# Two pages of each key unit gathered by GpSimd, and two query tiles moved into the tail of the compression

### What does this kernel compute?

```python
(..., n_q, n_cmp, n_slc, n_win, n_gate, m_gate) = split_cols(h @ lw['w_in'])
...
qn = rms_norm(n_q.reshape(B, T, G, P, DH), lw['q_norm']) * (DH ** -0.5)
...
def compressed_keys(cmp_kv, lw):
    kc = rms_norm(compress(cmp_kv[:, :, 0], lw['phi_k'], lw['cmp_pe'][0]), lw['k_norm'][0])
    vc = compress(cmp_kv[:, :, 1], lw['phi_v'], lw['cmp_pe'][1])
...
# sample rows: 8 sequences, each with 8 cached pages of 128 rows found through page_table
phys = page_table[b_idx, jp // bpp] * bpp + jp % bpp
past = pool_blocks[phys, :, :, g_idx]
s = jnp.einsum('bqgpd,bgqkd->bgpqk', q, kg)
```

### What was edited?

Two query tiles are projected inside the compression block, one ahead of the sums over the head and one behind them; the query block then begins with its third tile. The sums write other PSUM banks (4 to 7), and the small transposes of the values go to bank 4. In the sample attention, GpSimd gathers two pages of every paged unit up to unit 31, and SyncE loads two; from unit 32 on nothing changes.

```diff
+                w = open_slab(pe, "nq0")
+
+                def query_tile(i):
+                    proj_T(pe, ("nq", i), lambda k: w[:, k, i * P:(i + 1) * P], hT)
+
+                pe.wait_ge(sem("ct_sum"), 2 * (CTN - 1))
+                query_tile(0)
                 for i in range(2):
                     pe.wait_ge(sem("kc_sq"), i + 1)
                     for half in range(2):
-                        last = pe.matmul(pair[2 - i][:, half, 0:272], blk, SQ3[i][:, half * 272:(half + 1) * 272],
+                        last = pe.matmul(pair[2 + i][:, half, 0:272], blk, SQ3[i][:, half * 272:(half + 1) * 272],
                                          start=True, stop=True)
                     last.then_inc(sem("kc_ssum"), 1)
+                query_tile(1)
+                pe.wait_ge(sem("kc_ms"), 1)
                 for gp in range(2):
-                    last = pe.transpose(bank[6][0:NCP, gp * P:(gp + 1) * P], VC[:, NKC + gp * NCP:NKC + (gp + 1) * NCP],
+                    last = pe.transpose(bank[4][0:NCP, gp * P:(gp + 1) * P], VC[:, NKC + gp * NCP:NKC + (gp + 1) * NCP],
                                         ident)
...
                 for q in range(len(chain) + 3):
-                    if q < len(chain):
+                    if 2 <= q < len(chain):
                         proj(q)
                     if 1 <= q < len(chain) + 1:
                         sums(q - 1)
...
+        def pool_pages(n):
+
+            return 0 if not paged[n] else 2 if n < NKU + NUR else 1
...
                     if paged[n]:
-                        for i in range(3 if n < NKU + NUR else 2):
+                        for i in range(2):
                             load_page(sp, n, i)
...
-                    if n < NKU:
-                        _, t, bh = kunits[n]
-                        col = 16 + (4 * bh + 3) * NPG + t
-                    else:
-                        b, part = vunits[n - NKU]
-                        col = 80 + b * NPG + 4 * part + 3
-                    pool.indirect_dma_start(UR[n % NUR][:, 3, :], None, rows,
-                                            bass.IndirectOffsetOnAxis(gather[:, col:col + 1], 0)
-                                            ).then_inc(sem(POOLQ[n % NUR][0]), 16)
+                    for i in range(4 - pool_pages(n), 4):
+                        if n < NKU:
+                            _, t, bh = kunits[n]
+                            col = 16 + (4 * bh + i) * NPG + t
+                        else:
+                            b, part = vunits[n - NKU]
+                            col = 80 + b * NPG + 4 * part + i
+                        pool.indirect_dma_start(UR[n % NUR][:, i, :], None, rows,
+                                                bass.IndirectOffsetOnAxis(gather[:, col:col + 1], 0)
+                                                ).then_inc(sem(POOLQ[n % NUR][0]), 16)
```

More of the change, by code:

```diff
@@ L1701, in _ @@
                 act.wait_ge(sem("vc_turned"), 1)
-                own(act.activation(VCP[0:NCP, :], bank[6][0:NCP, 0:2 * P], ACT.Copy))
+                own(act.activation(VCP[0:NCP, :], bank[4][0:NCP, 0:2 * P], ACT.Copy))
             @block.vector
@@ L1746, in _ @@
                     dve.wait_ge(sem("kc_ssum"), i + 1)
-                    dve.tensor_scalar(SQ3[i].rearrange("p (a b) -> p a b", a=2), pair[2 - i][:, :, 0:272], 1.0 / DH, EPS,
+                    dve.tensor_scalar(SQ3[i].rearrange("p (a b) -> p a b", a=2), pair[2 + i][:, :, 0:272], 1.0 / DH, EPS,
                                       ALU.mult, ALU.add).then_inc(sem("kc_ms"), 1)
@@ L2252, in build, with hw_transfers @@
         POOLQ = [(f"cr_in{i}", 16 * 2 * (CTN - 1)) for i in range(2)] + [(f"unit_pool{i}", 0) for i in range(2, NUR)]
-        usp = [SPQ[n % NUR][1] + 16 * sum(3 if x else 1 for x in paged[n % NUR:n + 1:NUR]) for n in range(NKU + NVU)]
-        upool = [POOLQ[n % NUR][1] + 16 * sum(paged[n % NUR:n + 1:NUR]) for n in range(NKU + NVU)]
+        def pool_pages(n):
+            return 0 if not paged[n] else 2 if n < NKU + NUR else 1
+        def hw_transfers(n):
+            return 4 - pool_pages(n) if paged[n] else 1
+        usp = [SPQ[n % NUR][1] + 16 * sum(hw_transfers(x) for x in range(n % NUR, n + 1, NUR)) for n in range(NKU + NVU)]
+        upool = [POOLQ[n % NUR][1] + 16 * sum(pool_pages(x) for x in range(n % NUR, n + 1, NUR)) for n in range(NKU + NVU)]
         def wait_slot(eng, n):
```

### What does the profiler show before the change?

The page is one execution under the profiler, slowest core; times in us unless marked ns, Lnnn a source line. Parts: engine busy times, 40 slices in busy tenths (PEclk is TensorE's granted clock), DMA queues, the critical chain, the costliest instruction groups (busy, mean ns, idle before and its releaser), DMA issues. The chain is left out here.

```text
span 3801.6 us, 47446 instructions
## 1 busy us (share of the span) xinstructions
PE 3500.4 (92%) x17962; PEld 2719.8 (72%) x17962; DVE 1856.3 (49%) x3945; ACT 780.3 (21%) x1594; POOL 285.5 (8%) x396
## 2 busy tenths in 40 slices
PE   6999899889879998999988998989897799999999
PEld 5766765645548887888867677657555588878887
DVE  4714614547435553555565155145573455445555
ACT  2312313136310001000032132231463000010000
POOL 0000012014310000000000000110243100000000
PEclk9999989889889999999989999889899899999999
DMA  4120264130362221222132103531304523312231
GB/s 146 46 69 26 71 171 152 56 126 9 91 210 77 79 88 67 89 78 95 39 104 69 67 28 108 152 120 45 134 1 132 168 89 89 89 45 89 78 102 54
DMA packets 222178, 337.00 MB, mean 89 GB/s; under 512 B 56614, under 2 KB 122386, under 8 KB 217210
## 3 DMA queue, kind: packets, MB, share of 16 engines
q1 hardware_dynamic: 204474, 281.91, 23.0%
q0 software_dynamic: 8064, 43.00, 3.3%
q10 hardware_dynamic: 9408, 8.98, 0.7%
HBM read 313.50 MB, written 37.10 MB: 92 GB/s over the span
## 5 line engine op out<-in xcount | busy, mean ns | idle before, releaser
L367 PE MATMUL pair<-hT,ring 128*128 128x260 f32 (+1 forms) x2112 | 484.1, 391 | 36.7 <-PEq L1515 25.1
L367 PEld LDWEIGHTS pair<-hT,ring 128*128 128x128 f32 (+1 forms) x2112 | 402.5, 191 | 113.5 <-issue 46.4
L519 DVE TENSOR_TENSOR arena<-arena,pair 128x260 f32<-128x260 f32 x490 | 188.8, 421 | 406.9 <-PE pair L477 405.8
L382 PE MATMUL pair<-ring,hT 128*128 128x512 f32 (+2 forms) x800 | 311.7, 556 | 5.5 <-PEq L1358 5.5
L477 PE MATMUL pair<-hT,ring 128*128 128x260 f32 x1088 | 257.4, 391 | 6.3 <-DVE hT L676 3.4
L477 PE MATMUL pair<-hT,arena 128*128 128x260 f32 x1088 | 260.8, 383 | 1.2 <-DVE hT L500 1.2
L382 PEld LDWEIGHTS pair<-ring,hT 128*128 128x128 f32 (+1 forms) x800 | 151.8, 212 | 153.3 <-issue 152.7
L477 PE MATMUL pair<-oaT,arena 128*128 128x260 f32 x1056 | 253.6, 382 | 0.0
L477 PEld LDWEIGHTS pair<-hT,ring 128*128 128x128 f32 x1088 | 210.7, 194 | 41.5 <-issue 5.2
L477 PEld LDWEIGHTS pair<-hT,arena 128*128 128x128 f32 x1088 | 206.4, 190 | 33.8 <-issue 2.0
L477 PEld LDWEIGHTS pair<-oaT,arena 128*128 128x128 f32 x1056 | 200.7, 190 | 30.8
(11 more groups left out here) (412 smaller groups left out, 5247.5 us busy)
## 6 DMA issues: line engine op xcount, KB each, us to landing
ring<-in_w_in_dram SPq DMA_DIRECT2D x38, 2048.0 KB, 8.2
ring<-in_w_ffn_gate_dram SPq DMA_DIRECT2D x10, 2048.0 KB, 7.9
ring<-in_w_ffn_up_dram SPq DMA_DIRECT2D x10, 2048.0 KB, 7.8
ring<-in_w_ffn_down_dram SPq DMA_DIRECT2D x8, 2048.0 KB, 7.9
out_s_win_kv_dram<-in_cache_win_kv_dram SPq DMA_DIRECT2D x2, 8176.0 KB
arena<-in_cache_slc_kv_dram SPq DMA_DIRECT2D x88, 128.0 KB, 2.5
ring<-in_cache_slc_kv_dram SPq DMA_DIRECT2D x84, 128.0 KB, 2.3
ring<-in_w_in_dram SPq DMA_DIRECT2D x64, 128.0 KB, 2.9
```

The lines of the kernel that those rows point to most:

```text
L367: last = pe.matmul(pair[o][0:m, half, 0:HA], lhs(k), rhs[:, k, half * HA:(half + 1) * HA], start=(k == 0), stop=(k == nk - 1))
L382: last = pe.matmul(big[0:rows, 0:w], hT[:, k, tt * P:tt * P + rows], slab[:, k, 0:w], start=(k == 0), stop=(k == KT - 1))
L519: dve.tensor_tensor(dst, a, step_bank(q, prod), op).then_inc(sem("st_sums"), 1)
```

### How fast was the old version?

| what | value |
|---|---|
| time, median of 3 runs | 3798.07 us (3796.04 to 3803.89) |
| the profiled execution: its own time, its span | 3803.26 us, 3801.6 us |
| TensorE busy, share of the span; mean granted clock | 92%; 0.944 |
| VectorE, ScalarE, GpSimd busy | 49%, 21%, 8% |
| granted clock at 650 to 664 us, 664 to 672, 672 to 685 | 0.50, 0.50, 0.50 |
| granted clock at 685 to 693.5 us, 693.5 to 700 | 0.85, 1.00 |
| TensorE busy and granted clock at 990 to 1100 us | 81.28 of 110 us, 0.86 |
| first and last paged key unit of layer 0: TensorE starts | 999.49 us, 1055.32 us |
| first key unit of the window cache: TensorE starts | 1059.58 us |
| landing after issue, pages by SyncE (median) | 2.3 to 2.5 us |
| landing after issue, gathers by GpSimd (median) | 3.7 to 5.1 us |

### What was expected?

TensorE, busy for 92% of the span, was taken to set the time. The query tiles' 14 us and the key units' 24, over both layers, are 38 us off 3798; the forecast was 3762 us, range 3746 to 3784.

### Faster or slower?

Change in run time: -1.3%.

The change makes the kernel faster: 3750.58 us (median of 5 runs, 3749.61 to 3758.16) against 3799.02 us before (5 runs, 3796.04 to 3803.89), 48.4 us less. The ratio is 0.9873, with a 95% interval of 0.9861 to 0.9885. The profiled execution of the changed kernel took 3750.58 us, with a span of 3748.6 us; the one of before stood at 3803.26 and 3801.6.

The account below looks back on a forecast made before the run.

Parts of the forecast that it names:

- 14 us from the query tiles: Tail of the compression and query block: some 7 of 15.4 us won in each layer, 14 together.
- 24 from the gathers: Key units: 12 us per layer, 24 together, from two pages by SyncE and two gathered by GpSimd.
- the first wait for a page: Key units: of TensorE's 17.9 us of waits for pages, this one of 6.7 us stays.
- tile 0, moved ahead of the sums over the head in the compression's tail: Compression tail: runs from about 664.5 to 673 us; sums start there instead of at 667.7, store ends 3 to 4 us later.
- The wait of 2 us for the first sums of the query block: Query block, opening at about 688 us: waits some 2 us for the copy and square of tile 0.
- 15.4 less the 7 forecast: Query block: its first two tiles take 15.4 us, of which some 7 are won in each layer.
- the slower of the two queues: Key units, two pages each: SyncE needs 2.3 us, GpSimd 2.5, TensorE about 2.3 per unit, so supply nearly keeps up.
- most of 11 us from waits: Key units: of TensorE's 17.9 us of waits for pages, most of the 11 us beyond the first wait go.
- one or two taken back by waits for VectorE's softmax: Key units: TensorE's waits for VectorE's softmax take back one or two us of the gain.
- the clock would leave 0.50 earlier with fewer gaps: Key units: with fewer gaps the clock leaves 0.50 earlier than at 1016 us, worth a few us more.
- The strongest way to the other side: Tile 0 wholly at 0.50 holds sums back 10 us, and late gathers cost 5 us per layer: about 3810 us.
- Late gathers: Key units: gathers landing 4 to 5 us after issue make units wait longer than for SyncE's third page, 5 us per layer.

### Why was the prediction nearly right, and which terms were mis-sized?

The prediction said 3762 us with a range of 3746 to 3784; 3750.58 us was measured, 48.4 us less than before. Its own sum, 14 us from the query tiles and 24 from the gathers, is 38 us off 3798, which makes 3760.

**The main cause.** TensorE sets the time, and the change takes away its waits in two places of each layer. From the last transposes of the compression to the last sums of the query block, the traces with both moved tiles take 84.0 to 84.6 us and those without 93.0 to 94.6: 10 us per layer; TensorE's two waits there, 3.3 and 12.6 us in layer 0, became one of 7.3. In the key units, the traces with two gathers per unit take 70.4 to 72.3 us, and those with SyncE's three pages 81.2 to 84.2: 11 us per layer, of which about two thirds are waits and one third is a higher clock. That makes 42 us, and the first wait for a page, just ahead of the key units, is 0.8 us shorter per layer. A second pair of traces, in which the compression ran alike, differs by 43.4 us. Each part gave the same length of its stretch alone as together: with the query tiles alone the kernel took 3785.57 us, with the gathers alone 3775.58, against 3800.18 before.

**Tail and queries: the mechanism right, the size low (7 us per layer forecast, 10 measured).** It was said that tile 0, moved ahead of the sums over the head in the compression's tail, would take until 8.5 us behind the compression's last product, hold the sums back, and let the store of the normed keys end 3 to 4 us later. The tile took 8.2 us, and the store was issued 2.6 us later, because the sums ran at the full clock, in 2.00 us instead of 3.99, and VectorE made its two means in one go. The wait of 2 us for the first sums of the query block came as described (1.7 us), and so did the low clock behind it: these sums took 2.10 us where later ones took 1.04, and the third tile 8.62 where later ones took 7.18. These four prices make 6.8 us, where 15.4 less the 7 forecast leaves 8.4. The other term that was mis-sized is what the two tiles had cost in the query block. It was read as 15.4 us, from a row of layer 0 that its window cut one instruction short (15.65); in layer 1 of the same trace, and in both layers of the two other traces with both tiles there, they took 17.0 to 17.3. With the second tile put back into the query block, 4.6 and 4.7 us per layer were lost again: 8.69 us for the tile, less the 1.7, 1.1 and 1.4 us that it then saves behind the opening.

**Key units: 12 us per layer forecast, 11 measured.** The step that the slower of the two queues, SyncE's page loads and GpSimd's gathers, sets the pace held: for four units SyncE needed 8.5 to 8.9 us instead of 13.1 to 14.1, and with three gathers per unit, at 3.75 us for a unit, the key units were back at 83.5 and 83.7 us and the kernel at 3794.76. The first wait for a page stayed, 5.8 us for 6.7. The split was off. Forecast were most of 11 us from waits, and a few from the clock less one or two taken back by waits for VectorE's softmax, which did not come (3.7 us before and after); and two short waits, 4.3 us in layer 0, remain. Over both layers of three traces with SyncE's three pages and of three with two gathers, TensorE's mean idle time in the key units fell from 16.0 to 8.6 us and its busy time, for the same instructions, from 66.2 to 62.6. So 7.4 us are waits and 3.6 us the same work at a higher clock, which stood at 0.86 in layer 0 of the first trace before and at 0.96 after. It was forecast that the clock would leave 0.50 earlier with fewer gaps. It left it earlier, but not by fewer gaps at that point: in layer 0 the granted clock was 0.50, 0.50 and 0.69 in the first three stretches of 6 us before, and 0.76, 0.72 and 1.00 after, but TensorE idled 3.0 us of the first 12 in both. What lifted the clock there stays open.

**The strongest way to the other side did not come.** Feared was that tile 0 would run at 0.50 throughout and hold the sums back by 10 us; the granted clock was 0.87 while it ran, and the sums started 4.6 us later behind the last product than before. Late gathers were feared too: two short waits ahead of key units in layer 0, 4.3 us together, may be theirs, and they are less than was won. The longer, 2.98 us, stands ahead of the second unit, of whose two gathers the later one had a row of 1.83 us instead of 0.95.

**What lies between 42 and 48 us.** The prediction had no term for the compression ahead of its tail, which takes 113 us in some executions and 110 in others, in both kernels and in either layer. The first trace before had two slow ones and the first after two fast ones: 7 of their 53 us. The timed runs have no trace, so that the 48.4 us of the medians hold some of this too is likely, but not shown; nor does the sum of the two parts' own medians, 14.6 and 24.6 us, settle it, as the runs of the query tiles alone lie 16 us apart. Four traces with one slow and one fast compression each compare better: 3800.8 us before, 3781.0 with the query tiles alone, 3773.5 with the gathers alone, 3757.4 with both. That is 19.8 and 27.3 us alone and 43.4 together, so nothing shows that the two pay only together.

### What carries over to other kernels?

Where a block ends with a chain that TensorE waits out, work of the next block that needs nothing from the chain can be done inside it; what it wins is its length less the delay that it brings to the chain, the waits that it leaves at the start of the next block and what runs slowly behind them, and all of these can be read from a timeline. Where several queues fill one buffer, work out the time per unit of each and level them: here the gain was gone at three gathers, where the queue that got the work had become the slow one (3.75 us per unit, where SyncE had needed 3.5). Before a difference of two traces is put down to a change, look at stretches that the change does not touch, and take a second trace of both.

### What did the runs show of the hardware?

The clock in the compression was not expected to differ between executions of one program. TensorE ran at 0.99 to 1.00 of the full clock from 520 to 550 us in the first traces of both kernels; from 550 to 556 us the granted clock was 0.58 in the kernel before and 0.82 in the changed one, where both had run the same instructions up to there. Over the whole compression of layer 0 it was 0.90 and 0.94, TensorE was busy for 109.6 and 105.2 us with the same 540 instructions, and the stretch took 113.2 and 109.8 us. The second traces of both kernels show either length, one in each layer. The Trainium skill, "TensorE: Matmul & The Clock Gate", section "What's actually happening", says that the watch of the gate that sets TensorE's clock runs free and is not started anew with a kernel; the differing clock at one and the same place of the program agrees with that, but no run here shows that it is the cause.

A gather's row of 0.95 us is not the time until its data is there: the gathers landed 3.7 us after issue (median, both kinds of buffer), while GpSimd started the next one after 1.25 us. The Trainium skill, "Perfetto Trace Analysis", section "DMA Instruction — SWDGE (GPSIMD)", says that the end of such a row is the end of making the descriptors; the trace agrees.
